# One 8 KB gather for u and v, a 12-slot ring, weights by groups of four

## The chip, the cores and the metric

The kernel runs on one core of a Trainium2 chip. The metric is the device time of one execution in microseconds; the median of three runs of the kernel before is 1998.31 us (1996.56 to 1998.66).

## The reference

Two layers, each a token mixer followed by a PEER block, on 256 tokens of width 1024, all in float32. The token mixer is an input projection, two causal branches (attention and retention), gates and an output projection. The PEER block retrieves, for every token and each of 8 heads, 16 of 16,384 experts by product keys:

```python
def one_chunk(xc):                       # 128 tokens at a time
    q = jnp.einsum('ld,de->le', xc, w_query).reshape(L, PEER_HEADS, 2, PEER_KEY_DIM // 2)
    s = jnp.einsum('lhpd,pkd->lhpk', q, sub_keys)
    s_top, i_top = lax.top_k(s, PEER_TOPK)
    cand_s = s_top[:, :, 0, :, None] + s_top[:, :, 1, None, :]        # 16 x 16 pairs
    cand_i = i_top[:, :, 0, :, None] * PEER_N_KEYS + i_top[:, :, 1, None, :]
    fin_s, fin_pos = lax.top_k(cand_s, PEER_TOPK)
    fin_i = jnp.take_along_axis(cand_i, fin_pos, axis=-1)
    g = jax.nn.softmax(fin_s, axis=-1)
    u = expert_u[fin_i]                                               # 1024 floats per expert
    h = jax.nn.gelu(jnp.einsum('ld,lhkd->lhk', xc, u))
    v = expert_v[fin_i]
    return jnp.einsum('lhk,lhkd->ld', g * h, v)
x = layer_norm(DN_ALPHA * x + token_mixer(x), ln1_g, ln1_b)
x = layer_norm(DN_ALPHA * x + peer_ffn(x), ln2_g, ln2_b)
```

## The kernel before

Tokens lie on the 128 partitions, so a layer has 2 x 8 = 16 pairs of a token chunk and a head (called heads below), and each head gathers 16 rows of u and 16 rows of v. One gather is one indirect DMA on the GpSimd queue: 128 rows of 4 KB, one to a partition. VectorE selects the experts of head h+1 (`select`), then forms the 16 dot products of head h with the u rows (`dots`) and its 16 weights (`weights`). ScalarE turns each weight into a diagonal matrix, and TensorE sums the weighted v rows into PSUM (`sum_head`), after all queries and scores of the layer. GpSimd takes the indices of head h+1 into one of three buffers and then issues u gathers of head h+1 alternately with v gathers of head h. The u rows and the v rows have a ring of 8 slots each.

Of the kernel before, what the change touches and what calls it, by code (L numbers as in the profile page):

```python
# [23 lines left out]
R32 = mybir.dt.float32r  # L24
# [46 lines left out]
U_RING = 8  # L71
DIAGS = 4
# [4 lines left out]
FIRST_EXP = 7  # L77
IDX_BUFS = 3
assert (HEADS - 1) % IDX_BUFS == 0
# [57 lines left out]
def build(nc, x, w_in, w_moba_out, w_ret_out, w_out, ln1_g, ln1_b, peer_w_query, peer_sub_keys,  # L137
          peer_u, peer_v, ln2_g, ln2_b, consts, out):
    ctx = ExitStack()
    with ctx:  # L140
# [6 lines left out]

        const_sb = sb("const_sb", N_CONST)
        w_ring = sb("w_ring", W_RING * UNIT)
        arena = sb("arena", 2 * U_RING * D)  # L150
        x_sb = sb("x_sb", NT * D)
        merged_sb = sb("merged_sb", KD * SEQ)
        x_hi = sb("x_hi", KD * SEQ, R32)
        x_lo = sb("x_lo", KD * SEQ, R32)
        g_hi = sb("g_hi", G_RING * GRANULE, R32)
        g_lo = sb("g_lo", G_RING * GRANULE, R32)
# [5 lines left out]
        small = sb("small", 512)  # L162

# [12 lines left out]
        def cut(whole, sizes):  # L176
            at, parts = 0, []
            for s in sizes:
# [5 lines left out]
        gr, gT, va, vr, p0, p1, pT0, pT1 = cut(  # L184
            arena, (NT * D, 2 * KD * SEQ, NT * 512, NT * D, MH * P, MH * SEQ, MH * SEQ, MH * P))

        wo = [h.rearrange("p (k n) -> p k n", k=KD)
              for h in cut(arena, (NT * D + 2 * KD * SEQ, UNIT, UNIT))[1:]]
# [24 lines left out]
        qT_ring, key_T, diags, cur, cur2, cand, cand2, onehot = cut(  # L213
            y_sb, (2 * SEQ, 2 * NKEY, DIAGS * P, 2 * NKEY, 2 * NKEY, NSEL * NSEL, NSEL * NSEL, 2 * NSEL * NSEL))
        qT_ring = qT_ring.rearrange("p (r s) -> p r s", r=2)
        key_T = key_T.rearrange("p (q k) -> p q k", q=2)
        diags = diags.rearrange("p (r s) -> p r s", r=DIAGS)
# [3 lines left out]
        u_rows = arena[:, 0:U_RING * D].rearrange("p (r n) -> p r n", r=U_RING)  # L221
        v_rows = arena[:, U_RING * D:].rearrange("p (r n) -> p r n", r=U_RING)

        (negmax, rsum, rinv, stats, mv, nv, ny, nt, lbase, top, tidxf, fs, posf, picked, gexp, gsum, ginv, gh, hd,
         hx, hth, wts) = cut(small, (16, 16, 16, 48, 16, 8, 8, 8, 1, 32, 32, 16, 32, 32, 16, 1, 1, 16, 16, 16, 16, 16))
# [7 lines left out]
        tidx, pos, pos2, idx_next, *idx = cut(ints, (32, 16, 32, 16) + (NSEL,) * IDX_BUFS)  # L233
# [5 lines left out]
        acc = banks[:, 4:6, :]  # L239
# [5 lines left out]
        def a_bank(*name):  # L245
            return banks[:, 4 + A_FILLS.index(name) % 4, :]
# [23 lines left out]
        idx_taken = sem("idx_taken")  # L270
        idx_moved = sem("idx_moved")
# [6 lines left out]
        u_in = [sem(f"u_arrived{s}") for s in range(U_RING)]  # L278
        v_in = [sem(f"v_arrived{s}") for s in range(U_RING)]
        u_used = sem("u_used")  # L280
        v_used = sem("v_used")
        acc_free = sem("acc_free")
        out_done = sem("out_done")

        u_flat = peer_u.rearrange("l e d -> (l e) d")
        v_flat = peer_v.rearrange("l e d -> (l e) d")
# [34 lines left out]
        def _(sp):  # L321
            sp.dma_start(xs, x[0].rearrange("(t p) n -> p t n", p=P)).then_inc(const_in, 16)
            sp.dma_start(ident, consts[:, 0:P]).then_inc(const_in, 16)
            with sp.Fori(0, DEPTH) as l:

                sp.wait_ge(v_used, l * HEADS * NSEL + 1)
# [75 lines left out]
        def _(pe):  # L402
            pe.sem_inc(w_used, N_WHOLE)
            pe.sem_inc(v_used, U_RING)
            pe.wait_ge(const_in, 32)
            with pe.Fori(0, DEPTH) as l:
# [201 lines left out]
                for t in range(NT):  # L608
                    for hf in range(2):
                        bank = d_start("mix", hf, t)  # L610
                        pe.wait_ge(wo_in[hf], 16 * l + 16)
                        for k in range(KD):
                            last = pe.matmul(bank, mergedT[:, k, t * P:(t + 1) * P], wo[hf][:, k, :],  # L613
                                             start=(k == 0), stop=(k == KD - 1))
                        last.then_inc(d_full, 1)

                def x1_transposes(t):
                    pe.wait_ge(ln1_done, l * NT + t + 1)
                    for g in range(2):
                        bank = a_start("x1T", t, g)  # L620
# [6 lines left out]
                nq, ns = 2 + len(QUERY_STEPS), len(QUERY_STEPS)  # L627
                x1_transposes(0)
                keys = keys_sb[:, :].rearrange("p (q d) -> p q d", q=2)
                pe.wait_ge(keys_in, 16 * l + 16)  # L630
                for q in range(2):
                    pe.wait_ge(q_used, l * nq + q + 1)
                    pe.transpose(banks[:, q, 0:NKEY], keys[:, q, :], ident).then_inc(q_full, 1)

                def queries(n):
# [3 lines left out]
                    pe.wait_ge(q_used, l * nq + 2 + n + 1)  # L639
# [4 lines left out]
                    if hp % 4 == 3 and chunks[-1] == NT - 1:  # L644
                        pe.wait_ge(q_full, l * nq + 2 + n + 1)
                        pe.sem_inc(w_used, 1)

                def head_scores(n):
                    hp, chunks = QUERY_STEPS[n]
                    pe.wait_ge(q_used, l * nq + 2 + n + 3)  # L650
                    pe.wait_ge(s_used, l * (ns + 2) + n + 1)
                    for c in chunks:
                        last = pe.matmul(banks[:, 2 + n % 2, c * NKEY:(c + 1) * NKEY],  # L653
# [4 lines left out]
                for n, (hp, chunks) in enumerate(QUERY_STEPS):  # L658
                    if n == 4:
                        x1_transposes(1)  # L660
                    queries(n)
                    if n == 1:
                        d_ready("mix", 1, 1)
                    if n >= 1:
                        head_scores(n - 1)
                head_scores(ns - 1)


                for c in range(NT):
                    pe.wait_ge(acc_free, l * NT + c + 1)  # L670
                    for hf in range(2):
                        pe.matmul(acc[:, hf, :], alpha_i, xs[:, c, hf * BLK:(hf + 1) * BLK], start=True, stop=False)

                    def sum_head(i, closes=False):
                        for j in range(NSEL):
                            pe.wait_ge(diag_done, i * NSEL + j + 2)
                            pe.wait_ge(v_in[j % U_RING], i * (16 * NSEL // U_RING) + 16 * (j // U_RING + 1))
                            for hf in range(2):
# [535 lines left out]
```

## Time and profile before

| what | value |
|---|---|
| median of three runs | 1998.31 us |
| span of the profiled execution | 1997.3 us |
| PE busy | 1637.1 us (82%) |
| DVE busy | 1144.4 us (57%) |
| ACT busy | 435.8 us (22%) |
| POOL busy | 1266.0 us (63%) |
| gathers, queue q0 | 536.94 MB in 147456 packets, 67.9% of 16 engines |
| all DMA | 637.85 MB, mean 319 GB/s |

In 40 equal slices of the span, the busy share of the DMA engines in tenths and the rate are:

```profile
DMA  6346429799999999999944373379999999999996
GB/s 234 128 168 229 154 80 363 294 410 394 410 410 409 369 395 410 410 410 410 382 145 148 127 256 127 138 305 361 407 410 409 409 410 363 410 410 410 410 409 246
```

A slice is 50 us. Busy time is counted over the whole span, so it mixes the mixer stages (slices 1 to 6 and 21 to 26, about) with the expert stages (the others). PE is TensorE, DVE VectorE, ACT ScalarE, POOL GpSimd.

### The profile page before, as it was taken

The page shows a single profiled execution, that of the slowest core. Times are in us where ns is not written, and L with a number is a line of the kernel's source. Part 1 is how long each engine was busy: PE and PEld are TensorE (multiplying, and loading weights), DVE is VectorE, ACT ScalarE, POOL GpSimd, SP SyncE. Part 2 cuts the span into 40 slices and gives each one's busy share as a digit, 9 for nine tenths or more (in the row PEclk, how much of TensorE's full clock was granted, in tenths as well). Part 3 has the DMA queues.
Part 4 walks back from the last instruction along what each step waited for, and adds up shares of the span by engine and source line. Part 5 has one row for each costly group of instructions (what it writes and reads, how often), then busy time and mean ns, then how long its engine had stood idle before and what let it go on. Part 6 is the DMA issues. An engine that isn't in the chain of part 4 may idle for free.

```text
span 1997.3 us, 22232 instructions
## 1 busy us (share of the span) xinstructions
PE 1637.1 (82%) x5572; PEld 894.0 (45%) x5572; DVE 1144.4 (57%) x2833; ACT 435.8 (22%) x998; POOL 1266.0 (63%) x1180
## 2 busy tenths in 40 slices
PE   6999999777777777777879999997777777777777
PEld 5789867222222222222367897762222222222223
DVE  2315264776677776675233252747667777667742
ACT  3443211111111111111135441121111111111111
POOL 5666315577777677777466563237777776777773
PEclk9899999999999999999989999999999999999999
DMA  6346429799999999999944373379999999999996
GB/s 234 128 168 229 154 80 363 294 410 394 410 410 409 369 395 410 410 410 410 382 145 148 127 256 127 138 305 361 407 410 409 409 410 363 410 410 410 410 409 246
DMA packets 194809, 637.85 MB, mean 319 GB/s; under 512 B 17328, under 2 KB 17968, under 8 KB 194608
## 3 DMA queue, kind: packets, MB, share of 16 engines
q0 software_dynamic: 147456, 536.94, 67.9%
q1 hardware_dynamic: 45984, 94.70, 13.1%
q10 hardware_dynamic: 1296, 5.32, 0.7%
q8 instruction: 36, 0.59, 0.1%
q14 instruction: 37, 0.30, 0.0%
HBM read 635.84 MB, written 1.05 MB: 319 GB/s over the span
## 4 chain that ended last, share of the span: by engine, by line
PE 35%; issue 17%; POOL 16%; DMA 16%; DVE 12%; DVEq 2%; ACT 1%; POOLq 1%; ACTq 0%; SPq 0%; PEldq 0%
PE banks L448 17%; POOL arena L367 8%; POOL arena L360 8%; DMA arena<-in_peer_u,ints 7%; DMA arena<-in_peer_v,ints 6%; PE banks L679 6%; PE banks L641 5%; DVE arena L1105 4%; PE banks L613 3%; DVEq L861 2%; DMA w_ring<-in_peer_w_query 2%; PE banks L588 1%; PE banks L432 1%; DVE small L1093 1%; PE banks L653 1%
## 5 line engine op out<-in xcount | busy, mean ns | idle before, releaser
L679 PE MATMUL banks<-arena,y_sb 128*128 128x512 f32 x2048 | 993.4, 612 | 287.3 <-DMA arena<-in_peer_v,ints 280.5
L1105 DVE CUSTOM_DVE_ANT_0 arena<-arena,banks 128x1024 f32<-128x1024 f32 x512 | 609.2, 1219 | 325.8 <-DMA arena<-in_peer_u,ints 324.7
L679 PEld LDWEIGHTS banks<-arena,y_sb 128*128 128x128 f32 x2048 | 353.9, 190 | 927.9 <-ACT y_sb L831 423.6
L360 POOL DMA_INDIRECT arena<-in_peer_u,ints x512 | 485.6, 948 | 246.7 <-issue 122.2
L367 POOL DMA_INDIRECT arena<-in_peer_v,ints x512 | 482.9, 943 | 169.8 <-issue 135.5
L385 POOL TENSOR_TENSOR g_lo<-w_ring,g_hi 128x1024 fp32r<-128x1024 f32 x120 | 290.7, 2429 | 186.1 <-ACT g_hi L727 185.3
L831 ACT ACTIVATE y_sb<-const_sb,small 128x128 f32<-128x128 f32 x512 | 194.6, 398 | 801.5 <-PE banks L679 800.6
L727 ACT ACTIVATE g_hi<-w_ring 128x1024 fp32r<-128x1024 f32 x120 | 126.8, 1066 | 204.1 <-PE banks L448 197.4
L641 PE MATMUL banks<-merged_sb,w_ring 128*128 128x256 f32 (+1 forms) x640 | 123.0, 347 | 8.2 <-DMA w_ring<-in_peer_w_query 6.2
L448 PE MATMUL banks<-g_hi,x_hi 128*128 128x512 f32 x288 | 117.0, 406 | 13.2 <-DVE x_lo L930 12.7
L448 PE MATMUL banks<-g_lo,x_hi 128*128 128x512 f32 x288 | 115.7, 402 | 0.0
L448 PE MATMUL banks<-g_hi,x_lo 128*128 128x512 f32 x288 | 115.4, 401 | 0.0
L641 PEld LDWEIGHTS banks<-merged_sb,w_ring 128*128 128x128 f32 x640 | 104.1, 196 | 19.5 <-DMA w_ring<-in_peer_w_query 6.6
L448 PE MATMUL banks<-x_hi,g_hi 128*128 128x256 f32 x384 | 109.1, 284 | 1.0 <-PE banks L588 1.0
L448 PE MATMUL banks<-x_lo,g_hi 128*128 128x256 f32 x384 | 108.7, 283 | 0.0
L448 PE MATMUL banks<-x_hi,g_lo 128*128 128x256 f32 x384 | 108.7, 283 | 0.0
L448 PEld LDWEIGHTS banks<-x_hi,g_hi 128*128 128x128 f32 x384 | 73.7, 192 | 2.0 <-issue 1.8
L375 POOL COPY ints<-ints 128x16 uint32<-128x16 uint32 x32 | 6.6, 206 | 106.5 <-DVE ints L1098 106.4
L448 PEld LDWEIGHTS banks<-x_lo,g_hi 128*128 128x128 f32 x384 | 73.7, 192 | 0.0
L448 PEld LDWEIGHTS banks<-x_hi,g_lo 128*128 128x128 f32 x384 | 73.7, 192 | 0.0
L448 PEld LDWEIGHTS banks<-g_hi,x_hi 128*128 128x128 f32 x288 | 56.5, 196 | 27.5 <-issue 15.8
L826 ACT ACTIVATE small<-small 128x16 f32<-128x16 f32 x32 | 6.9, 217 | 263.8 <-DVE small L1118 263.3
(125 smaller groups left out, 1193.8 us busy)
## 6 DMA issues: line engine op xcount, KB each, us to landing
w_ring<-in_w_in SPq DMA_DIRECT2D x26, 2048.0 KB, 7.7
w_ring<-in_peer_w_query SPq DMA_DIRECT2D x8, 2048.0 KB, 9.4
arena<-in_w_out SPq DMA_DIRECT2D x4, 2048.0 KB, 12.8
w_ring<-in_w_ret_out SPq DMA_DIRECT2D x4, 2048.0 KB, 7.7
arena<-in_peer_u,ints POOLq DMA_INDIRECT x512, 6.6
arena<-in_peer_v,ints POOLq DMA_INDIRECT x512, 6.6
w_ring<-in_w_moba_out SPq DMA_DIRECT2D x2, 2048.0 KB, 9.0
lnp_sb<-in_ln_g ACTq DMA_DIRECT2D x4, 512.0 KB, 4.1
```

The lines of the kernel that those rows point to most:

```text
L360: pool.indirect_dma_start(u_rows[:, j % U_RING, :], None, u_flat, bass.IndirectOffsetOnAxis(ap=idx[b][:, j:j + 1], axis=0)).then_inc(u_in[ ...
L367: pool.indirect_dma_start(v_rows[:, j % U_RING, :], None, v_flat, bass.IndirectOffsetOnAxis(ap=idx[b][:, j:j + 1], axis=0)).then_inc(v_in[ ...
L385: pool.tensor_tensor(lo, w, hi.bitcast(F32), ALU.subtract).then_inc(lo_done, 1)
L432: last = pe.transpose(bank[:, c * P:(c + 1) * P], tile, ident)
L448: mm = pe.matmul(bank, x_part[a], w_part[b], start=first and n == 0, stop=last and n == 2)
L613: last = pe.matmul(bank, mergedT[:, k, t * P:(t + 1) * P], wo[hf][:, k, :], start=(k == 0), stop=(k == KD - 1))
L641: last = pe.matmul(banks[:, n % 2, tok], w[:, k, (hp % 4) * P:(hp % 4 + 1) * P], xT[:, k, tok], start=(k == 0), stop=(k == KD - 1))
L679: last = pe.matmul(acc[:, hf, :], diags[:, j % DIAGS, :], v_rows[:, j % U_RING, hf * BLK:(hf + 1) * BLK], start=False, stop=closes and j = ...
L727: act.activation(hi, w, ACT.Copy).then_inc(hi_done, 1)
L831: act.activation(diags[:, j % DIAGS, :], ident, ACT.Copy, scale=wts[:, j:j + 1]).then_inc(diag_done, 1)
L861: dve.drain()
L1105: dve.tensor_tensor_reduce(out=row, in0=row, in1=x_ps, scale=1.0, scalar=0.0, op0=ALU.mult, op1=ALU.add, accum_out=hd[:, j:j + 1]).then_in ...
```

## The change

The host joins u and v to one table, so that one gather brings 128 rows of 8 KB, u in the first half and v in the second. The two rings become one of 12 slots, which shares its memory with mixer buffers. VectorE handles a head in four groups of four rows, and the four parts of the selection of the next head stand between the groups: `select_halves` (copy, first top 8 of each half), `select_pairs` (second top 8, the 16 x 16 sums), `select_final` (top 16 of the sums) and `select_experts` (their expert numbers). The bodies of these parts are the lines of the old `select` in the same order. Indices are written straight to one of three buffers. Tanh, diagonals and v sums go by the same groups. Eight of the 20 query steps stay ahead of the heads; the other 12 stand inside the first six heads. The two token chunks sum into different PSUM banks.

```diff
-U_RING = 8
-DIAGS = 4
+UV_RING = 12
+GROUP = 4
+N_GROUP = NSEL // GROUP
+DIAGS = 2 * GROUP
+N_ROWS = HEADS * NSEL
+SLOT_TURNS = [len(range(s, N_ROWS, UV_RING)) for s in range(UV_RING)]
...
+        uv_rows = arena[:, 0:UV_RING * 2 * D].rearrange("p (r n) -> p r n", n=2 * D)
+        WO_SLOT = UV_RING - 2 * UNIT // (2 * D)
...
-        acc = banks[:, 4:6, :]
+        acc = (banks[:, 4:6, :], banks[:, 2:4, :])
...
-            def u_gather(i, b, j):
-                pool.wait_ge(u_used, i * NSEL + j + 1)
-                pool.sem_inc(order, 1)
-                pool.indirect_dma_start(u_rows[:, j % U_RING, :], None, u_flat,
-                                        bass.IndirectOffsetOnAxis(ap=idx[b][:, j:j + 1], axis=0)
-                                        ).then_inc(u_in[j % U_RING], 16)
-            def v_gather(i, b, j):
-                pool.wait_ge(v_used, i * NSEL + j + 1)
-                pool.sem_inc(order, 1)
-                pool.indirect_dma_start(v_rows[:, j % U_RING, :], None, v_flat,
-                                        bass.IndirectOffsetOnAxis(ap=idx[b][:, j:j + 1], axis=0)
-                                        ).then_inc(v_in[j % U_RING], 16)
-            def take(i, b):
-                pool.wait_ge(sel_done, i + 1)
-                pool.sem_inc(order, 1)
-                pool.tensor_copy(idx[b], idx_next).then_inc(idx_moved, 1)
-                pool.wait_ge(idx_moved, i + 1)
-                pool.sem_inc(idx_taken, 1)
             with pool.Fori(0, DEPTH) as l:
                 for n in range(N_GRAN):
...
                     pool.wait_ge(hi_done, l * N_GRAN + n + 1)
                     pool.sem_inc(order, 1)
                     pool.tensor_tensor(lo, w, hi.bitcast(F32), ALU.subtract).then_inc(lo_done, 1)
-                take(l * HEADS, 0)
-                for j in range(NSEL):
-                    u_gather(l * HEADS, 0, j)
-                with pool.Fori(1, HEADS, IDX_BUFS) as h:
-                    for step in range(IDX_BUFS):
-                        b = (1 + step) % IDX_BUFS
-                        i = l * HEADS + h + step
-                        take(i, b)
-                        for j in range(NSEL):
-                            u_gather(i, b, j)
-                            v_gather(i - 1, (b - 1) % IDX_BUFS, j)
-                for j in range(NSEL):
-                    v_gather(l * HEADS + HEADS - 1, (HEADS - 1) % IDX_BUFS, j)
+                for h in range(HEADS):
+                    pool.wait_ge(sel_done, l * HEADS + h + 1)
+                    pool.sem_inc(order, 1)
+                    for j in range(NSEL):
+                        n = h * NSEL + j
+                        if n == WO_SLOT:
+                            pool.wait_ge(d_full, l * ND + ND)
+                            pool.sem_inc(order, 1)
+                        pool.wait_ge(uv_used, l * N_ROWS + n + 1)
+                        pool.sem_inc(order, 1)
+                        pool.indirect_dma_start(uv_rows[:, n % UV_RING, :], None, uv_flat,
+                                                bass.IndirectOffsetOnAxis(ap=idx[h % IDX_BUFS][:, j:j + 1], axis=0)
+                                                ).then_inc(uv_in[n % UV_RING], 16)
...
+                def query_pair(n):
                     queries(n)
-                    if n == 1:
-                        d_ready("mix", 1, 1)
-                    if n >= 1:
-                        head_scores(n - 1)
-                head_scores(ns - 1)
-                for c in range(NT):
-                    pe.wait_ge(acc_free, l * NT + c + 1)
-                    for hf in range(2):
-                        pe.matmul(acc[:, hf, :], alpha_i, xs[:, c, hf * BLK:(hf + 1) * BLK], start=True, stop=False)
-                    def sum_head(i, closes=False):
-                        for j in range(NSEL):
-                            pe.wait_ge(diag_done, i * NSEL + j + 2)
-                            pe.wait_ge(v_in[j % U_RING], i * (16 * NSEL // U_RING) + 16 * (j // U_RING + 1))
-                            for hf in range(2):
-                                last = pe.matmul(acc[:, hf, :], diags[:, j % DIAGS, :],
-                                                 v_rows[:, j % U_RING, hf * BLK:(hf + 1) * BLK],
-                                                 start=False, stop=closes and j == NSEL - 1)
-                            last.then_inc(v_used, 1)
-                    with pe.Fori(c * PH, (c + 1) * PH - 1) as h:
-                        sum_head(l * HEADS + h)
-                    sum_head(l * HEADS + (c + 1) * PH - 1, closes=True)
+                    queries(n + 1)
+                    head_scores(n)
+                    head_scores(n + 1)
+                mix(0, 0)
+                mix(0, 1)
+                mix(1, 0)
+                x1_transposes(0)
+                keys = keys_sb[:, :].rearrange("p (q d) -> p q d", q=2)
+                pe.wait_ge(keys_in, 16 * l + 16)
+                for q in range(2):
+                    pe.transpose(banks[:, q, 0:NKEY], keys[:, q, :], ident).then_inc(q_full, 1)
+                query_pair(0)
+                mix(1, 1)
+                query_pair(2)
+                x1_transposes(1)
+                query_pair(4)
+                query_pair(6)
+                def weighted_rows(h, g):
+                    c = h // PH
+                    for j in range(g * GROUP, (g + 1) * GROUP):
+                        n = h * NSEL + j
+                        pe.wait_ge(diag_done, l * N_ROWS + n + 1)
+                        for hf in range(2):
+                            last = pe.matmul(acc[c][:, hf, :], diags[:, n % DIAGS, :],
+                                             uv_rows[:, n % UV_RING, D + hf * BLK:D + (hf + 1) * BLK],
+                                             start=False, stop=(h % PH == PH - 1 and j == NSEL - 1))
+                        last.then_inc(uv_used, 1)
+                for h in range(HEADS):
+                    if h % PH == 0:
+                        c = h // PH
+                        for hf in range(2):
+                            pe.matmul(acc[c][:, hf, :], alpha_i, xs[:, c, hf * BLK:(hf + 1) * BLK],
+                                      start=True, stop=False)
+                    n = EARLY + 2 * h
+                    weighted_rows(h, 0)
+                    if n < NS:
+                        queries(n)
+                    weighted_rows(h, 1)
+                    if n < NS:
+                        head_scores(n)
+                        queries(n + 1)
+                    weighted_rows(h, 2)
+                    if n < NS:
+                        head_scores(n + 1)
+                    weighted_rows(h, 3)
...
-                def final_exp(i):
-                    act.wait_ge(sel_done, i + 1)
+                         banks[:, n % 2, SEQ:2 * SEQ].rearrange("p (c k) -> p c k", c=NT)[:, cs, :], s_used)
+                def query_pair_out(n):
+                    query_out(n)
+                    query_out(n + 1)
+                    scores_out(n)
+                    scores_out(n + 1)
+                def final_exp(h):
+                    act.wait_ge(sel_done, l * HEADS + h + 1)
                     act.activation(gexp, fs, ACT.Exp, bias=negmax[:, 0:1], accum_out=gsum).then_inc(fexp_done, 1)
-                def tanh_of(i):
-                    act.wait_ge(pre_done, i + 1)
-                    act.activation(hth, hx, ACT.Tanh, scale=GELU_C).then_inc(tanh_done, 1)
-                def diagonals(i):
-                    for j in range(NSEL):
-                        act.wait_ge(v_used, i * NSEL + j + 1 + U_RING - DIAGS)
-                        act.activation(diags[:, j % DIAGS, :], ident, ACT.Copy,
+                def tanh_of(h, g):
+                    cols = slice(g * GROUP, (g + 1) * GROUP)
+                    act.wait_ge(pre_done, (l * HEADS + h) * N_GROUP + g + 1)
+                    act.activation(hth[:, cols], hx[:, cols], ACT.Tanh, scale=GELU_C).then_inc(tanh_done, 1)
+                def diagonals(h, g):
+                    act.wait_ge(wts_done, (l * HEADS + h) * N_GROUP + g + 1)
+                    for j in range(g * GROUP, (g + 1) * GROUP):
+                        n = h * NSEL + j
+                        act.wait_ge(uv_used, l * N_ROWS + n + 1 + UV_RING - DIAGS)
+                        act.activation(diags[:, n % DIAGS, :], ident, ACT.Copy,
                                        scale=wts[:, j:j + 1]).then_inc(diag_done, 1)
...
+                for h in range(HEADS):
+                    n = EARLY + 2 * h
+                    for g in range(N_GROUP):
+                        tanh_of(h, g)
+                        if g == N_GROUP - 1 and h < HEADS - 1:
+                            final_exp(h + 1)
+                        diagonals(h, g)
+                        if g == 1 and n < NS:
+                            query_out(n)
+                        if g == 2 and n < NS:
+                            scores_out(n)
+                            query_out(n + 1)
+                        if g == 3 and n < NS:
+                            scores_out(n + 1)
...
+                    dve.tensor_tensor(idx[h % IDX_BUFS], picked[:, 0, :], picked[:, 1, :],
+                                      ALU.add).then_inc(sel_done, 1)
+                def dots(h, g):
+                    for j in range(g * GROUP, (g + 1) * GROUP):
+                        n = h * NSEL + j
+                        s = n % UV_RING
+                        dve.wait_ge(uv_in[s], l * 16 * SLOT_TURNS[s] + 16 * (n // UV_RING + 1))
+                        row = uv_rows[:, s, 0:D]
                         dve.tensor_tensor_reduce(out=row, in0=row, in1=x_ps, scale=1.0, scalar=0.0, op0=ALU.mult,
-                                                 op1=ALU.add, accum_out=hd[:, j:j + 1]).then_inc(u_used, 1)
-                    settle()
-                def weights(i):
-                    dve.tensor_tensor(hx, hd, hd, ALU.mult)
-                    dve.wait_ge(fexp_done, i + 2)
+                                                 op1=ALU.add, accum_out=hd[:, j:j + 1])
+                    settle()
+                def gates(h):
+                    dve.wait_ge(fexp_done, l * HEADS + h + 1)
                     dve.reciprocal(ginv, gsum)
                     settle()
-                    dve.tensor_scalar(hx, hx, GELU_A, 1.0, ALU.mult, ALU.add)
-                    dve.tensor_scalar(gh, gexp, ginv, 0.5, ALU.mult, ALU.mult)
-                    settle()
-                    dve.tensor_tensor(hx, hx, hd, ALU.mult).then_inc(pre_done, 1)
-                    dve.tensor_tensor(gh, gh, hd, ALU.mult)
-                    settle()
-                    dve.wait_ge(tanh_done, i + 1)
-                    dve.wait_ge(diag_done, i * NSEL + 1)
-                    dve.scalar_tensor_tensor(wts, hth, 1.0, gh, ALU.add, ALU.mult).then_inc(wts_done, 1)
+                    dve.tensor_scalar(gq, gexp, ginv, 0.5, ALU.mult, ALU.mult)
+                    settle()
+                def before_tanh(g):
+                    c = slice(g * GROUP, (g + 1) * GROUP)
+                    dve.scalar_tensor_tensor(hx[:, c], hd[:, c], GELU_A, hd[:, c], ALU.mult, ALU.mult)
+                    dve.tensor_tensor(gh[:, c], gq[:, c], hd[:, c], ALU.mult)
+                    settle()
+                    dve.scalar_tensor_tensor(hx[:, c], hx[:, c], 1.0, hd[:, c], ALU.add,
+                                             ALU.mult).then_inc(pre_done, 1)
+                def weights(h, g):
+                    c = slice(g * GROUP, (g + 1) * GROUP)
+                    dve.wait_ge(tanh_done, (l * HEADS + h) * N_GROUP + g + 1)
+                    dve.scalar_tensor_tensor(wts[:, c], hth[:, c], 1.0, gh[:, c], ALU.add,
+                                             ALU.mult).then_inc(wts_done, 1)
                 def dot_operand(c):
...
                 def second_norm(c):
                     dve.wait_ge(lnp_in, 64 * l + 64)
-                    dve.wait_ge(v_used, (l * HEADS + (c + 1) * PH) * NSEL + U_RING)
+                    dve.wait_ge(uv_used, l * N_ROWS + (c + 1) * PH * NSEL + UV_RING)
                     for hf in range(2):
-                        dve.bn_stats(stats[:, hf, :], acc[:, hf, :])
+                        dve.bn_stats(stats[:, hf, :], acc[c][:, hf, :])
                     settle()
                     dve.bn_aggr(mv[:, 0, :], stats[:, 0:2, :])
                     rsqrt(1, EPS, 1.0)
                     o = xs[:, c, :]
-                    dve.scalar_tensor_tensor(o, acc.rearrange("p a n -> p (a n)"), mv[:, 0, 0:1], lnp[:, 0, :],
-                                             ALU.subtract, ALU.mult).then_inc(acc_free, 1)
+                    dve.scalar_tensor_tensor(o, acc[c].rearrange("p a n -> p (a n)"), mv[:, 0, 0:1], lnp[:, 0, :],
+                                             ALU.subtract, ALU.mult)
                     settle()
                     dve.scalar_tensor_tensor(o, o, ny[:, 0:1], lnp[:, 1, :], ALU.mult, ALU.add).then_inc(ln2_done, 1)
-                base = l * HEADS
-                select(base, 0, fresh=4)
-                dve.wait_ge(a_used, l * NA + NA + 4)
-                dot_operand(0)
-                select(base + 1, 1, fresh=6)
-                dots(base)
-                weights(base)
-                with dve.Fori(1, PH) as h:
-                    select(base + h + 1, h + 1, fresh=2 * h + 10)
-                    dots(base + h)
-                    weights(base + h)
-                dot_operand(1)
-                select(base + PH + 1, PH + 1)
-                dots(base + PH)
-                weights(base + PH)
-                second_norm(0)
-                with dve.Fori(PH + 1, HEADS - 1) as h:
-                    select(base + h + 1, h + 1)
-                    dots(base + h)
-                    weights(base + h)
-                dots(base + HEADS - 1)
-                weights(base + HEADS - 1)
+                    settle()
+                residual(0, 0)
+                residual(0, 1)
+                first_norm(0)
+                residual(1, 0)
+                select_halves(0)
+                select_pairs()
+                select_final()
+                select_experts(0)
+                residual(1, 1)
+                first_norm(1)
+                for h in range(HEADS):
+                    if h % PH == 0:
+                        dot_operand(h // PH)
+                    more = h + 1 < HEADS
+                    dots(h, 0)
+                    gates(h)
+                    before_tanh(0)
+                    if more:
+                        select_halves(h + 1)
+                    weights(h, 0)
+                    dots(h, 1)
+                    before_tanh(1)
+                    if more:
+                        select_pairs()
+                    weights(h, 1)
+                    if h == PH:
+                        second_norm(0)
+                    dots(h, 2)
+                    before_tanh(2)
+                    if more:
+                        select_final()
+                    weights(h, 2)
+                    dots(h, 3)
+                    before_tanh(3)
+                    if more:
+                        select_experts(h + 1)
+                    weights(h, 3)
                 second_norm(1)
```

## Rows read from the trace of the kernel before

**Rows 1.** Windows: us, busy time of each engine (instructions), PE clock, DMA share, GB/s

```profile
345.00:350.00 5.00, 4.18 (x15) 2.25 (x16) 2.04 (x12) 2.94 (x10) 0.00 (x0) 1.00 0.01 6
355.00:360.00 5.00, 5.00 (x13) 2.17 (x12) 4.65 (x10) 1.20 (x3) 0.01 (x1) 1.00 0.00 0
360.00:365.00 5.00, 2.66 (x7) 0.87 (x5) 5.00 (x11) 0.80 (x2) 3.78 (x5) 1.00 0.61 190
...
500.00:600.00 100.00, 76.54 (x157) 26.54 (x158) 69.50 (x197) 16.21 (x48) 73.96 (x81) 1.00 1.03 410
```

**Rows 2.** Timeline of DVE in one head: start, duration, instruction, idle before it

```profile
720.51 1.22 DVE L1105 CUSTOM_DVE_ANT_0 arena<-arena,banks 128x1024 f32<-128x1024 f32 x1 [1.34 <-DMA arena<-in_peer_u,ints]
...
730.33 0.17 DVE L1080 TENSOR_SCALAR ints<-ints 128x16 uint32<-128x16 uint32 x1
...
733.65 0.18 DVE L1098 TENSOR_TENSOR ints<-small 128x16 uint32<-128x16 f32 x1
```

**Rows 3.** Timeline of POOL where the gathers of layer 0 resume

```profile
359.99 0.94 POOL L360 DMA_INDIRECT arena<-in_peer_u,ints  x1 [26.07 <-PE banks L679]
```

More of the change, by code:

```diff
@@ L145, in sem @@
             return ctx.enter_context(nc.semaphore(name))
+        with ExitStack() as shared:
+            x_hi, x_lo, g_hi, g_lo = [
+                shared.enter_context(nc.sbuf_tensor(name, [P, cols], R32))
+                for name, cols in (("x_hi", KD * SEQ), ("x_lo", KD * SEQ), ("g_hi", G_RING * GRANULE),
+                                   ("g_lo", G_RING * GRANULE))]
+        R32_COLS = 2 * KD * SEQ + 2 * G_RING * GRANULE
+        arena = sb("arena", 25 * D)
         const_sb = sb("const_sb", N_CONST)
         w_ring = sb("w_ring", W_RING * UNIT)
-        arena = sb("arena", 2 * U_RING * D)
         x_sb = sb("x_sb", NT * D)
         merged_sb = sb("merged_sb", KD * SEQ)
[L153 to L156, printed above, removed]
         qk_sb = sb("qk_sb", 4 * 4 * SEQ)
@@ L162, in build @@
         small = sb("small", 512)
+        diag_sb = sb("diag_sb", DIAGS * P)
         def const(name):
@@ L182, in cut @@
             return parts
-        gr, gT, va, vr, p0, p1, pT0, pT1 = cut(
-            arena, (NT * D, 2 * KD * SEQ, NT * 512, NT * D, MH * P, MH * SEQ, MH * SEQ, MH * P))
+        _, gr, gT, va, vr, p0, p1, pT0, pT1 = cut(
+            arena, (R32_COLS, NT * D, 2 * KD * SEQ, NT * 512, NT * D, MH * P, MH * SEQ, MH * SEQ, MH * P))
+        uv_rows = arena[:, 0:UV_RING * 2 * D].rearrange("p (r n) -> p r n", n=2 * D)
+        WO_SLOT = UV_RING - 2 * UNIT // (2 * D)
         wo = [h.rearrange("p (k n) -> p k n", k=KD)
-              for h in cut(arena, (NT * D + 2 * KD * SEQ, UNIT, UNIT))[1:]]
+              for h in cut(arena, (WO_SLOT * 2 * D, UNIT, UNIT))[1:]]
         va = va.rearrange("p (t n) -> p t n", t=NT)
@@ L220, in build @@
         onehot4 = onehot.rearrange("p (q k a) -> p q k a", q=2, a=NSEL)
[L221 to L225, printed above, removed]
+        (negmax, rsum, rinv, stats, mv, nv, ny, nt, lbase, top, tidxf, fs, posf, picked, gexp, gsum, ginv, gq, gh, hd,
+         hx, hth, wts) = cut(small, (16, 16, 16, 48, 16, 8, 8, 8, 1, 32, 32, 16, 32, 32, 16, 1, 1, 16, 16, 16, 16, 16,
+                                     16))
         stats = stats.rearrange("p (n c) -> p n c", c=6)
@@ L277, in build @@
         diag_done = sem("diag_done")
[L278 to L282, printed above, removed]
+        uv_in = [sem(f"uv_arrived{s}") for s in range(UV_RING)]
+        uv_used = sem("uv_used")
         out_done = sem("out_done")
-        u_flat = peer_u.rearrange("l e d -> (l e) d")
-        v_flat = peer_v.rearrange("l e d -> (l e) d")
+        uv_flat = peer_uv.rearrange("l e d -> (l e) d")
         def unit(kind, n):
@@ L607, in _, with mix @@
                 d_ready("br", 1, 1, 1)
-                for t in range(NT):
-                    for hf in range(2):
[L610 to L615, printed above, removed]
+                def mix(t, hf):
+                    bank = d_start("mix", hf, t)
+                    pe.wait_ge(wo_in[hf], 16 * l + 16)
+                    for k in range(KD):
+                        last = pe.matmul(bank, mergedT[:, k, t * P:(t + 1) * P], wo[hf][:, k, :],
+                                         start=(k == 0), stop=(k == KD - 1))
+                    last.then_inc(d_full, 1)
                 def x1_transposes(t):
@@ L619, in x1_transposes @@
                     for g in range(2):
-                        bank = a_start("x1T", t, g)
+                        if t == 0:
+                            bank = a_start("x1T", t, g)
+                        else:
+                            a_ready("x1T", 0, g)
+                            bank = a_bank("x1T", t, g)
                         transposes([xs[:, t, (4 * g + c) * P:(4 * g + c + 1) * P] for c in range(4)],
@@ L623, in x1_transposes @@
                     a_ready("x1T", t, 1)
[L627 to L633, printed above, removed]
                 def queries(n):
@@ L649, in head_scores @@
                     hp, chunks = QUERY_STEPS[n]
-                    pe.wait_ge(q_used, l * nq + 2 + n + 3)
-                    pe.wait_ge(s_used, l * (ns + 2) + n + 1)
+                    pe.wait_ge(q_used, l * NQ + 2 + n + 1)
                     for c in chunks:
-                        last = pe.matmul(banks[:, 2 + n % 2, c * NKEY:(c + 1) * NKEY],
+                        last = pe.matmul(banks[:, n % 2, SEQ + c * NKEY:SEQ + (c + 1) * NKEY],
                                          qT_ring[:, n % 2, c * P:(c + 1) * P], key_T[:, hp % 2, :],
@@ L795, in _ @@
                 hi_parts(QUARTERS * N_IN, N_GRAN)
-                nq, ns = 2 + len(QUERY_STEPS), len(QUERY_STEPS)
-                transposed("x1T", xT, 0)
-                for q in range(2):
-                    act.wait_ge(q_full, l * nq + q + 1)
-                    copy(key_T[:, q, :], banks[:, q, 0:NKEY], q_used)
                 by_head = scores.rearrange("p (c h k) -> p c h k", c=NT, k=NKEY)
@@ L834, in _ @@
-                for n in range(ns):
-                    if n == 4:
-                        transposed("x1T", xT, 1)
-                        norm_parameters(ln2_g, ln2_b)
-                    query_out(n)
-                    if n >= 1:
-                        scores_out(n - 1)
-                    if n == FIRST_EXP:
-                        final_exp(l * HEADS)
-                scores_out(ns - 1)
-                act.drain().then_inc(s_used, 2)
-                with act.Fori(0, HEADS - 1) as h:
-                    i = l * HEADS + h
-                    tanh_of(i)
-                    act.wait_ge(wts_done, i + 1)
-                    final_exp(i + 1)
-                    diagonals(i)
@@ new lines, in _ @@
+                transposed("x1T", xT, 0)
+                for q in range(2):
+                    act.wait_ge(q_full, l * NQ + q + 1)
+                    copy(key_T[:, q, :], banks[:, q, 0:NKEY], q_used)
+                query_pair_out(0)
+                query_pair_out(2)
+                final_exp(0)
+                transposed("x1T", xT, 1)
+                norm_parameters(ln2_g, ln2_b)
+                query_pair_out(4)
+                query_pair_out(6)
+                for h in range(HEADS):
[12 more added lines that the diff above has]
+                            scores_out(n + 1)
@@ L1025, in _, with residual, first_norm @@
                 dve.wait_ge(lnp_in, 64 * l + 32)
-                for t in range(NT):
-                    for hf in range(2):
-                        o = xs[:, t, hf * BLK:(hf + 1) * BLK]
-                        dve.scalar_tensor_tensor(o, o, 2.0 * ALPHA, d_wait("mix", hf, t), ALU.mult,
-                                                 ALU.add).then_inc(d_used, 1)
-                        settle()
-                        dve.bn_stats(stats[:, hf, :], o)
+                def residual(t, hf):
+                    o = xs[:, t, hf * BLK:(hf + 1) * BLK]
+                    dve.scalar_tensor_tensor(o, o, 2.0 * ALPHA, d_wait("mix", hf, t), ALU.mult,
+                                             ALU.add).then_inc(d_used, 1)
+                    settle()
+                    dve.bn_stats(stats[:, hf, :], o)
+                def first_norm(t):
                     settle()
@@ L1039, in _, with fresh_scores, select_halves @@
                     dve.scalar_tensor_tensor(o, o, ny[:, 0:1], lnp[:, 1, :], ALU.mult, ALU.add).then_inc(ln1_done, 1)
-                settle()
-                def select(i, h, fresh=None):
-                    if fresh is not None:
-                        dve.wait_ge(s_used, l * (len(QUERY_STEPS) + 2) + fresh)
-                    dve.tensor_copy(cur.rearrange("p q k -> p (q k)"), scores[:, bass.ds(h * 2 * NKEY, 2 * NKEY)])
+                    settle()
+                pair = [P, NSEL, NSEL]
+                def fresh_scores(h):
+                    hp = 2 * (h % PH) + 1
+                    n = hp + 4 * (h // PH) if hp < 4 else hp + 4
+                    dve.wait_ge(s_used, l * NS + n + 1)
+                def select_halves(h):
+                    fresh_scores(h)
+                    dve.tensor_copy(cur.rearrange("p q k -> p (q k)"), scores[:, h * 2 * NKEY:(h + 1) * 2 * NKEY])
                     settle()
@@ L1078, in select, with select_experts @@
                     settle()
+                def select_experts(h):
                     dve.tensor_scalar(pos2[:, 0, :], pos, 4, None, ALU.logical_shift_right)
@@ L1096, in select @@
                     settle()
-                    dve.wait_ge(idx_taken, i + 1)
-                    dve.tensor_tensor(idx_next, picked[:, 0, :], picked[:, 1, :], ALU.add).then_inc(sel_done, 1)
-                def dots(i):
-                    for j in range(NSEL):
-                        dve.wait_ge(u_in[j % U_RING], i * (16 * NSEL // U_RING) + 16 * (j // U_RING + 1))
-                        row = u_rows[:, j % U_RING, :]
+                    dve.tensor_tensor(idx[h % IDX_BUFS], picked[:, 0, :], picked[:, 1, :],
+                                      ALU.add).then_inc(sel_done, 1)
```

58 lines of the change are left out of this document (22 added, 36 removed).

## The prediction

> What bounds the expert stage is the transfer of the rows. In mid-stage the DMA engines are full at 410 GB/s while PE is busy 77% and DVE 70% [rows 1], and DVE waits 1.34 us for the next u row before a dot product [rows 2]. The bytes stay the same, so halving the number of gathers relieves GpSimd, which is not the limit. A joined row of 1.05 MB takes 2.56 us at 410 GB/s, a head 41 us. Whether 8 KB packets move faster than 4 KB ones no row shows; I allow 0 to 4%, about 25 us of the 1300 us of gathers.
>
> What the change adds lies on the path. Before, the experts of the next head are chosen before the dots of this one, so GpSimd always has indices. Now their numbers come from select_experts, which stands after the fourth group of dots, and those need the last row of this head. So at every head boundary the queue runs dry: a last dot of 1.22 us, about 0.8 us of drain and small operations, select_experts 3.5 us (730.33 to 733.83) [rows 2], and from issue to first bytes about 2.7 us (issue at 359.99, 190 GB/s over 360 to 365 being 2.3 us of full rate) [rows 1, 3], with semaphores about 9 us. Fifteen boundaries in each of two layers make 270 us. Inside a head a group's slots come free some 18 us after its first row lands, below the 31 us turn of 12 slots, so the ring itself holds.
>
> What it takes away: the pause at the start of the stage, where GpSimd waits 26 us and the DMA engines stand still for about 18 us [rows 1, 3], as queries no longer precede the v sums, and a few us at the end of each stage; 25 us a layer, 50 in all.
>
> Sum: 1998 + 270 - 50 - 25 = 2193 us.
>
> It ends on the other side if 8 KB packets run some 20% faster than 4 KB ones, as DMA time per packet and not bytes would then have been the limit: 1300 us of gathers shrink by 215 and the time is about 1975 us.
>
> I predict 2190 us, with a range of 2110 to 2265. Chances: faster by over 0.2% 0.06, within 0.2% 0.02, slower by over 0.2% 0.92.

## The result and the profile after

The kernel after takes 2227.49 us (median of four runs, 2226.0 to 2228.42) against 1997.43 us for the kernel before in the same comparison. The ratio is 1.1156, with a 95% interval of 1.114 to 1.1171: 230 us slower. Of the four executions of the last kernel told below, one took 3930.62 us where the other three took 1947.41 to 1949.15 us; its ratio goes by those three, and what made the one so long is not known.

First the page of the profile of the kernel after: its slices of 56 us, its gather queue, and the groups of the dot products, of the sums of v rows and of the gathers (total busy, mean ns of one, idle time before them and its main releaser).

```profile
PEclk9999989888878787888889999888988888878887
DMA  6336288788888788778834361888888888877885
GB/s 232 139 133 234 82 359 339 306 329 340 341 343 346 325 336 346 309 305 346 331 133 150 133 219 70 359 341 332 331 332 343 343 336 341 345 324 302 332 334 248
...
q0 software_dynamic: 73728, 536.90, 59.0%
...
L665 PE MATMUL banks<-arena,diag_sb 128*128 128x512 f32 x2048 | 1029.2, 662 | 486.6 <-ACT diag_sb L832 484.8
L1121 DVE CUSTOM_DVE_ANT_0 arena<-arena,banks 128x1024 f32<-128x1024 f32 x512 | 620.1, 1221 | 569.0 <-DMA arena<-in_peer_uv,ints 567.9
L380 POOL DMA_INDIRECT arena<-in_peer_uv,ints x512 | 482.3, 942 | 1202.2 <-PE banks L665 581.3
```

The same groups in the kernel before, where u and v had a gather each:

```profile
L679 PE MATMUL banks<-arena,y_sb 128*128 128x512 f32 x2048 | 993.4, 612 | 287.3 <-DMA arena<-in_peer_v,ints 280.5
L1105 DVE CUSTOM_DVE_ANT_0 arena<-arena,banks 128x1024 f32<-128x1024 f32 x512 | 609.2, 1219 | 325.8 <-DMA arena<-in_peer_u,ints 324.7
L360 POOL DMA_INDIRECT arena<-in_peer_u,ints x512 | 485.6, 948 | 246.7 <-issue 122.2
L367 POOL DMA_INDIRECT arena<-in_peer_v,ints x512 | 482.9, 943 | 169.8 <-issue 135.5
```

The gathered bytes are the same (536.94 MB before, 536.90 MB after), the expert stages no longer run at 410 GB/s but at some 335 GB/s, and all three engines of the stage wait longer. So the DMA engines themselves stood idle. Where, the windows over one head boundary of layer 0 show (the columns are those of rows 1):

```profile
930.00:938.00 8.00, 4.95 (x12) 1.90 (x10) 5.14 (x17) 0.21 (x1) 0.00 (x0) 1.00 1.02 425
938.00:940.00 2.00, 1.22 (x2) 0.53 (x3) 1.95 (x4) 1.28 (x4) 0.00 (x0) 0.85 1.00 418
940.00:942.00 2.00, 2.00 (x4) 0.90 (x3) 1.49 (x3) 0.00 (x0) 0.00 (x0) 0.50 0.93 381
942.00:944.00 2.00, 2.00 (x4) 0.79 (x4) 0.78 (x3) 0.00 (x0) 0.00 (x0) 0.79 0.06 25
944.00:946.00 2.00, 2.00 (x6) 0.95 (x5) 1.70 (x9) 0.21 (x1) 0.00 (x0) 1.00 0.00 0
946.00:948.00 2.00, 1.62 (x4) 0.38 (x2) 1.85 (x5) 0.00 (x0) 0.00 (x0) 1.00 0.00 0
948.00:950.00 2.00, 0.50 (x1) 0.39 (x2) 0.67 (x4) 1.24 (x6) 0.31 (x1) 0.92 0.00 0
950.00:952.00 2.00, 2.00 (x3) 0.67 (x2) 0.00 (x0) 0.33 (x2) 1.56 (x2) 0.50 0.47 78
952.00:954.00 2.00, 2.00 (x5) 0.89 (x4) 0.00 (x0) 0.00 (x0) 1.53 (x2) 0.73 0.89 360
954.00:964.00 10.00, 4.33 (x11) 1.59 (x9) 4.28 (x7) 0.00 (x0) 7.56 (x9) 0.97 1.00 420
```

From about 942 to 951 us next to nothing moves. On both sides of the stop the rate is 418 to 425 GB/s, a little above the 410 of before. VectorE's timeline over the same stretch answers to rows 2: the last dot product of one head, the first and the last operation of `select_experts`, and the first dot product of the next head.

```profile
943.53 1.22 DVE L1121 CUSTOM_DVE_ANT_0 arena<-arena,banks 128x1024 f32<-128x1024 f32 x1 [1.22 <-DMA arena<-in_peer_uv,ints]
...
945.22 0.17 DVE L1094 TENSOR_SCALAR ints<-ints 128x16 uint32<-128x16 uint32 x1
...
948.55 0.17 DVE L1111 TENSOR_TENSOR ints<-small 128x16 uint32<-128x16 f32 x1
...
955.27 1.22 DVE L1121 CUSTOM_DVE_ANT_0 arena<-arena,banks 128x1024 f32<-128x1024 f32 x1 [6.45 <-DMA arena<-in_peer_uv,ints]
```

And GpSimd's timeline, which answers to rows 3: the fourteenth and the last gather of the one head, and the first gathers of the next three.

```profile
925.65 0.93 POOL L380 DMA_INDIRECT arena<-in_peer_uv,ints  x1 [1.09 <-issue]
...
928.77 0.93 POOL L380 DMA_INDIRECT arena<-in_peer_uv,ints  x1 [0.79 <-PE banks L665]
949.69 0.93 POOL L380 DMA_INDIRECT arena<-in_peer_uv,ints  x1 [19.98 <-DVE ints L1111]
...
999.36 0.93 POOL L380 DMA_INDIRECT arena<-in_peer_uv,ints  x1 [19.33 <-DVE ints L1111]
...
1048.90 0.94 POOL L380 DMA_INDIRECT arena<-in_peer_uv,ints  x1 [20.31 <-DVE ints L1111]
```

The last gather of the head is issued at 928.77, and GpSimd then waits 20 us, until the indices of L1111 are written. The first gathers of the heads follow each other by 49.7 and 49.5 us here (49.9 on average from 849.38 to 1048.90). Before, the same distance is read from the copies of the indices, and is 40.7 us:

```profile
797.39 0.21 POOL L375 COPY ints<-ints 128x16 uint32<-128x16 uint32 x1
...
838.13 0.21 POOL L375 COPY ints<-ints 128x16 uint32<-128x16 uint32 x1
```

One more view, the start of the second layer norm of layer 0 in the kernel before and in the kernel after. It marks the end of the first expert stage: 110 us later than before, half of the loss.

```profile
998.23 1.29 DVE L1134 BATCH_NORM_STATS2 small<-banks 128x6 f32<-128x512 f32 x2 [28.43 <-PE banks L679]
```

```profile
1108.30 1.30 DVE L1158 BATCH_NORM_STATS2 small<-banks 128x6 f32<-128x512 f32 x2 [9.44 <-PE banks L665]
```

### The profile page after: what moved, and what is told of

The parts are those of the page before. It is cut to its first block, busy times and chain, and to the rows that moved or that the text cites. A ratio compares the mean times of both kernels' runs of the same rounds, so it can differ in the third digit from the quotient of the medians.

```text
span 2226.6 us, 20989 instructions
## 1 busy us (share of the span) xinstructions
PE 1665.0 (75%) x5572; PEld 969.9 (44%) x5572; DVE 1196.9 (54%) x3185; ACT 422.2 (19%) x1094; POOL 777.0 (35%) x636
## 3 DMA queue, kind: packets, MB, share of 16 engines
q0 software_dynamic: 73728, 536.90, 59.0%
HBM read 635.84 MB, written 1.05 MB: 286 GB/s over the span
## 4 chain that ended last, share of the span: by engine, by line
PE 38%; DMA 32%; DVE 13%; issue 8%; POOL 4%; DVEq 2%; ACT 1%; POOLq 0%; ACTq 0%; SPq 0%
DMA arena<-in_peer_uv,ints 32%; PE banks L432 16%; PE banks L665 15%; POOL arena L380 4%; DVE arena L1121 4%; PE banks L622 3%; DVEq L866 2%; PE banks L597 1%; PE banks L572 1%; PE banks L416 1%; DVE small L1107 1%; DVE ints L1062 1%; ACT diag_sb L832 1%; DVE y_sb L1063 1%; DVE y_sb L1104 1%
## 5 line engine op out<-in xcount | busy, mean ns | idle before, releaser
L665 PE MATMUL banks<-arena,diag_sb 128*128 128x512 f32 x2048 | 1029.2, 662 | 486.6 <-ACT diag_sb L832 484.8
L1121 DVE CUSTOM_DVE_ANT_0 arena<-arena,banks 128x1024 f32<-128x1024 f32 x512 | 620.1, 1221 | 569.0 <-DMA arena<-in_peer_uv,ints 567.9
L380 POOL DMA_INDIRECT arena<-in_peer_uv,ints x512 | 482.3, 942 | 1202.2 <-PE banks L665 581.3
L665 PEld LDWEIGHTS banks<-arena,diag_sb 128*128 128x128 f32 x2048 | 427.3, 213 | 1067.2 <-ACT diag_sb L832 554.5
L824 ACT ACTIVATE small<-small 128x4 f32<-128x4 f32 x128 | 26.4, 206 | 1020.8 <-DVE small L1139 1020.8
L832 ACT ACTIVATE diag_sb<-const_sb,small 128x128 f32<-128x128 f32 x512 | 163.1, 389 | 193.7 <-DVE small L1146 191.9
L432 PEld LDWEIGHTS banks<-g_lo,x_hi 128*128 128x128 f32 x288 | 56.5, 196 | 11.7
L432 PEld LDWEIGHTS banks<-g_hi,x_lo 128*128 128x128 f32 x288 | 56.2, 195 | 12.2
```

The costliest lines, as they stand in the source:

```text
L380: pool.indirect_dma_start(uv_rows[:, n % UV_RING, :], None, uv_flat, bass.IndirectOffsetOnAxis(ap=idx[h % IDX_BUFS][:, j:j + 1], axis=0)). ...
L432: mm = pe.matmul(bank, x_part[a], w_part[b], start=first and n == 0, stop=last and n == 2)
L665: last = pe.matmul(acc[c][:, hf, :], diags[:, n % DIAGS, :], uv_rows[:, n % UV_RING, D + hf * BLK:D + (hf + 1) * BLK], start=False, stop=( ...
L824: act.activation(hth[:, cols], hx[:, cols], ACT.Tanh, scale=GELU_C).then_inc(tanh_done, 1)
L832: act.activation(diags[:, n % DIAGS, :], ident, ACT.Copy, scale=wts[:, j:j + 1]).then_inc(diag_done, 1)
L1121: dve.tensor_tensor_reduce(out=row, in0=row, in1=x_ps, scale=1.0, scalar=0.0, op0=ALU.mult, op1=ALU.add, accum_out=hd[:, j:j + 1])
```

## The experiments

Two theories were set against each other. By the first, the indices of the next head come too late, as `select_experts` stands behind the last group of dots. By its rival, the 12 slots of the ring come free too late, because a slot is now held until its v half has been summed; GpSimd's 581.3 us of idle time before L380 that the page puts down to PE speak for it. On a gap that comes back on the engine that should be full, the Trainium skill ("Perfetto Trace Analysis", Optimization Strategy) says that it can mean too little SBUF or PSUM for the next tile, and names the buffer count; this would be the rival. The four kernels below are the kernel after with one edit each.

### The experts chosen before the last dots

```diff
-                    dots(h, 3)
-                    before_tanh(3)
                     if more:
                         select_experts(h + 1)
+                    dots(h, 3)
+                    before_tanh(3)
                     weights(h, 3)
```

> Theory (indices come too late): the four rows of the last group, about 9.9 us of transfer, now cover select_experts (3.5 us) and the issue of the next gather. The stop of the DMA engines at a head boundary, now about 10 us, falls to 1 or 2 us; 30 boundaries give back about 255 us, so about 1970 us (1945 to 2000), which is just under the kernel before. Rival (the 12 slots come free too late, as GpSimd's 581 us of waits on PE suggest): the order of VectorE's work before the last dots doesn't free a slot earlier, so the time stays near 2227 us, above 2200.

Measured: 2017.08 us (2013.9 to 2018.34), ratio to before 1.0094 (1.0077 to 1.0111). Moving one block of VectorE work over another gives back 210 us of the 230. The stop has shrunk, but to more than I expected. Windows over one boundary of this kernel:

```profile
770.00:772.00 2.00, 2.00 (x3) 0.72 (x3) 1.77 (x5) 0.37 (x2) 0.00 (x0) 0.50 0.97 406
772.00:774.00 2.00, 2.00 (x4) 0.70 (x3) 1.93 (x5) 0.00 (x0) 0.64 (x1) 0.50 0.13 53
774.00:776.00 2.00, 2.00 (x5) 0.88 (x4) 2.00 (x5) 0.00 (x0) 1.39 (x3) 0.66 0.59 106
776.00:778.00 2.00, 2.00 (x6) 0.91 (x5) 1.58 (x6) 0.37 (x3) 1.70 (x2) 1.00 0.90 377
```

From 772 to 776 us, 53 and 106 GB/s are moved instead of some 420, a loss of about 3.2 us where 1 to 2 were expected. The first gathers of two heads are issued at 773.36 and 816.75, 43.4 us apart. The direction is that of the first theory, but the time lies 17 us above the expected range, and the kernel is still 0.9% slower than the one before instead of just faster; the rival's number (above 2200) is far off.

### The experts worked out twice

```diff
                     if more:
+                        select_experts(h + 1, last=False)
                         select_experts(h + 1)
```

With `last=False` all of the part runs but its last operation, the write of the indices.

> The expert numbers of the next head are worked out twice in the same place. Theory (indices come too late): every one of the 30 boundaries grows by the repeated part, 3.4 us, so 2227 + 102 = 2329 us (2315 to 2345). Rival (slots): only the last group's slots come free 3.4 us later, which are asked for eight rows on, so under 30 us is added.

Measured: 2319.74 us (2317.36 to 2322.11), ratio 1.1606 (1.1583 to 1.1629). That is 92.3 us above the kernel after, 3.1 us for each of 30 boundaries: VectorE work at this place is paid nearly one for one in time. At the boundary read in this kernel's trace the repeated part takes 3.3 us, from its first operation to the first of the second pass:

```profile
766.76 0.17 DVE L1094 TENSOR_SCALAR ints<-ints 128x16 uint32<-128x16 uint32 x1
...
770.08 0.17 DVE L1094 TENSOR_SCALAR ints<-ints 128x16 uint32<-128x16 uint32 x1
```

### A ring of 10 slots

```diff
-UV_RING = 12
+UV_RING = 10
...
-        WO_SLOT = UV_RING - 2 * UNIT // (2 * D)
+        WO_SLOT = 8
```

The second edit leaves the output weights of the mixer where they lay in the shared memory.

> Ten slots instead of twelve. Theory (indices come too late): GpSimd asks for a used slot well ahead of need, within a head the DMA engines stay full or nearly so, and the boundary stays as it is: 2227 us, at most 30 us more. Rival (slots are the limit): the rate follows the number of slots, so the 50 us of a head grow towards 60 us and the time by some 200 to 320 us.

Measured: 2225.65 us (2223.44 to 2230.53), ratio 1.1132 (1.1113 to 1.115), against 1.1156 (1.114 to 1.1171) with 12 slots: no slower. Windows of this kernel inside a head and at its end:

```profile
810.00:820.00 10.00, 0.23 (x1) 0.23 (x2) 6.75 (x24) 0.89 (x4) 2.08 (x3) 0.61 1.01 427
820.00:830.00 10.00, 10.00 (x17) 4.21 (x18) 7.58 (x22) 2.08 (x8) 3.01 (x3) 0.70 1.01 422
830.00:838.00 8.00, 6.82 (x16) 2.66 (x14) 5.19 (x17) 0.21 (x1) 2.81 (x3) 1.00 1.02 423
840.00:850.00 10.00, 8.38 (x16) 3.16 (x15) 7.20 (x22) 1.06 (x6) 0.00 (x0) 0.85 0.30 124
```

The DMA engines stay full within the head with two slots fewer, and stop at its end as before. The rival falls. GpSimd's wait on PE is a wait ahead of need: while it waits, gathers it has already issued keep the engines full.

### The selection one group earlier

```diff
                         select_halves(h + 1)
+                        select_pairs()
...
                     before_tanh(1)
                     if more:
-                        select_pairs()
+                        select_final()
...
                     before_tanh(2)
                     if more:
-                        select_final()
+                        select_experts(h + 1)
                     weights(h, 2)
                     dots(h, 3)
                     before_tanh(3)
-                    if more:
-                        select_experts(h + 1)
                     weights(h, 3)
```

> Every part of the next head's selection that can move goes one group earlier, so that the indices are there before the last group's dots begin. Theory (indices come too late): no stop is left at 30 boundaries; 16 rows at the rate inside a head, about 2.47 us each, make 39.6 us instead of 50.0, so 2227 - 312 = 1915 us (1900 to 1950), some 4% below the kernel before. Rival (slots): above 2200 us.

Measured: 1948.28 us, ratio 0.9748 (0.9728 to 0.9767). The whole loss is gone, and the rest of the change turns out to be worth 50 us. The first gathers of two heads, and windows before and after the second of them (789.27) was issued:

```profile
748.17 0.94 POOL L380 DMA_INDIRECT arena<-in_peer_uv,ints  x1 [8.10 <-DVE ints L1111]
...
789.27 0.94 POOL L380 DMA_INDIRECT arena<-in_peer_uv,ints  x1 [8.15 <-DVE ints L1111]
```

```profile
776.00:778.00 2.00, 2.00 (x6) 0.83 (x5) 1.71 (x7) 0.09 (x1) 0.94 (x1) 1.00 1.01 422
790.00:792.00 2.00, 2.00 (x6) 0.88 (x5) 1.82 (x4) 0.00 (x0) 1.39 (x3) 1.00 0.73 201
792.00:794.00 2.00, 2.00 (x6) 0.95 (x5) 0.96 (x1) 0.00 (x0) 1.62 (x2) 1.00 0.96 397
```

A head takes 41.1 us, not the 39.6 expected: GpSimd still waits 8 us for the indices, and a dip of about 1 us is left (201 GB/s from 790 to 792). Over all 30 boundaries the first gathers are 41.9 us apart here and 51.2 us apart in the kernel after; 30 times the difference is 278 us, and the two kernels are 279 us apart. The heads run at about the pace of before (40.7 us), and the 50 us come from elsewhere, from the start and the end of the stages. The first gather of layer 0 in the kernel before:

```profile
292.80 1.12 POOL L360 DMA_INDIRECT arena<-in_peer_u,ints  x1 [3.44 <-issue]
```

And in this kernel the first gather, the stretch in which the DMA engines of the kernel before stood still, and the start of the second layer norm of layer 0:

```profile
280.99 1.08 POOL L380 DMA_INDIRECT arena<-in_peer_uv,ints  x1 [46.23 <-issue]
...
340.00:350.00 10.00, 5.71 (x14) 2.25 (x12) 6.79 (x29) 0.21 (x1) 3.89 (x5) 0.89 1.02 424
350.00:360.00 10.00, 9.14 (x18) 4.17 (x19) 9.16 (x26) 2.77 (x9) 2.81 (x3) 0.77 1.01 419
...
970.89 1.30 DVE L1158 BATCH_NORM_STATS2 small<-banks 128x6 f32<-128x512 f32 x2 [9.54 <-PE banks L665]
```

## Why the prediction was right, and which terms were off

**Main cause: the indices of the next head come too late.** The kernel after takes 2227.49 us against 1997.43 us because the DMA engines, which set the pace of the expert stages, stand still for about 10 us between two heads. The work that turns the top 16 into expert numbers (`select_experts`, 3.5 us) stands behind the last four dot products of the head before, which need that head's last gathered row. So no gather of the next head can be issued until all of this head's rows have landed. At one boundary of the trace the rate falls from 418 GB/s to next to nothing from about 942 to 951 us and returns to 420. With that one block moved ahead of the last four dot products, the kernel took 2017.08 us; with every part of the selection a group of rows earlier (the early selection below), 1948.28 us; with the block run twice in its place, 2319.74 us.

**The limit was named rightly.** The prediction held that the transfer of the rows, not GpSimd, bounds the stage. Halving the gathers took GpSimd's busy time from 1266.0 to 777.0 us of the whole kernel, and bought nothing by itself: with the early selection, where the stop is nearly gone, a head takes 41.1 us against 40.7 us before.

**The stop was forecast at 9 us for each of 30 boundaries, 270 us; it was 10 us, about 300.** This is the term that was mis-sized. Measured at one boundary: the last dot product starts at 943.53, `select_experts` at 945.22, the indices are written at 948.7, the gather is issued at 949.69, and the rate is back to 360 GB/s in the window from 952 us. What the windows from 940 to 954 us fall short of 420 GB/s is 10.0 us of transfer. The forecast gave a last dot and small operations 2.0 us, `select_experts` 3.5, issue to first bytes 2.7, and all semaphores 0.8. The trace has 1.7 us, 3.5 us and 2.2 us (up to full rate) for the first three. But from the last bytes to the start of the last dot 1.6 us are lost, and from the written indices to the gather's issue 1.0 us: 2.6 us where 0.8 were allowed. That the stop exists, where it comes from and that it is paid at every boundary was forecast rightly.

**The faster packets, 25 us, came about as forecast, within the heads.** The distance between heads grew from 40.7 to 49.9 us, by 9.2 us and not by the 10.0 of the stop: the other 0.8 us, some 25 us over the heads, are gained in transfer. The rate says the same, 418 to 425 GB/s against 410, and so does the queue, which spent 0.590 x 2226.6 x 16 / 65536 = 0.321 us of an engine on 8 KB, against 2 x 0.679 x 1997.3 x 16 / 131072 = 0.331 us before, 3% less. The forecast was the middle of an allowed 0 to 4%, with no row behind it, so its fit is in part luck.

**The pause at the start and the tail at the end were forecast at 50 us together.** Thirty times 9.2 us is 276 us; taking 230 from it leaves 46 us gained elsewhere, and the kernel with the early selection measures nearly the same thing, 50 us faster than before with nearly equal heads. In layer 0 of that kernel the first gather is issued at 280.99 us instead of 292.80, the stretch from 340 to 360 us, in which the DMA engines of the kernel before had stood still for most of the time, runs at 419 to 424 GB/s, and the stage ends at 970.89 instead of 998.23 us, 27 us earlier. So the total of this term was right, its make-up only in part: the prediction named the pause of 18 us and "a few us" at the end, and not the first gather, 12 us earlier. How the 27 us divide is not shown. From the last dot product to the norm it took 30 us before (968 to 998 us), as v rows were still gathered then, and 12 us after (1096.65 to 1108.30 us). These 18 us are no gain of their own: before, the last u rows had been gathered ahead of the last v rows, so the last dot product came early, and and the 12 us of the first gather, the 18 of the pause and these 18 would be more than the 27.

In sum the stop at its measured size gives 1998 + 300 - 50 - 25 = 2223 us. The 30 us of the stop are nearly all of what 2193 lacked; the last 4 us are the 46 us that remain for the start and the end, in place of 50.

**The strongest case for the other side needed 8 KB rows to run 20% faster than 4 KB ones.** They run 3% faster. Its sum was also wrong: it took 215 us off 2193, in which 25 us had already been taken off for faster packets. Without counting them twice it gives 1998 + 270 - 50 - 215 = 2003 us and not 1975, so even 20% would not have made the kernel faster. The Trainium skill ("DMA: Bandwidth & Descriptors", Where 436 GB/s comes from) puts the ceiling of the fabric at 435 GB/s, and the traces agree: with 410 GB/s on 4 KB rows and at most 427 GB/s on 8 KB rows over windows of 8 to 10 us, no such gain was to be had.

**The ring was judged rightly.** The prediction said that slots come free some 18 us after the first row of a group lands, well below the 31 us in which 12 rows are moved. With 10 slots in place of 12 the kernel took 2225.65 us, as fast as with 12, and within a head the DMA engines still ran at 422 to 427 GB/s. That GpSimd's idle time is mostly put down to the v sums on PE (581.3 us) is therefore no evidence of a small ring. A bubble that repeats is taken by the Trainium skill ("Perfetto Trace Analysis", Optimization Strategy) as a possible sign of too few buffers; here the trace does not bear that out, and the late index explains it.

**In the experiments two sizes were off.** With the expert numbers worked out ahead of the last four dot products I expected the stop to shrink to 1 or 2 us and the time to be about 1970 us; about 3.2 us of transfer were still lost at the boundary seen, a head took 43.4 us, and the time was 2017.08 us. The four rows of the last group cover 9.9 us, but VectorE needs the final top 16 and the expert numbers in this time, and issue and start of the transfer come on top. With the selection a whole group earlier I expected 39.6 us for a head and 1915 us, and measured 41.1 us and 1948.28 us.

## What to carry to other kernels

When a gather's indices are computed on the engine that also consumes the gathered rows, ask where the next indices stand in that engine's order: they must be ready, with the time from issue to first bytes added, before the last row of the present batch lands. Splitting such work into groups to fill waits is sound only if its last part is not behind the last wait. A producer's long wait for buffers is harmless as long as the transfer queue is full meanwhile; look at the rate in windows of 2 us before making a ring larger.

## What the runs showed of the hardware

- 8 KB rows gathered by indirect DMA moved at 418 to 425 GB/s, 4 KB rows at 410 GB/s. One indirect DMA cost GpSimd 0.94 us in both cases, for 0.52 MB or 1.05 MB.
- The granted clock of TensorE fell to 0.50 (1.2 of 2.4 GHz) in windows after the engine had waited for diagonals, and the mean of a v matmul rose from 612 to 662 ns. Within the heads this cost nothing visible: the kernel with the early selection also has windows at 0.50 (770 to 774 us) while the DMA engines run at 422 to 430 GB/s. At the end of a stage, where only v sums are left, it does cost: the last 16 matmuls of layer 0 ran in part at the low clock (0.50 from 1101 to 1103 us) and took 8.83 us in the kernel after, and an earlier group of 16, run at 1.00, took 7.13 us in the kernel with the early selection.

```profile
1099.43 8.83 PE L665 MATMUL banks<-arena,diag_sb 128*128 128x512 f32 x16 [4.36 <-ACT diag_sb L832]
```

```profile
949.28 7.13 PE L665 MATMUL banks<-arena,diag_sb 128*128 128x512 f32 x16 [2.20 <-ACT diag_sb L832]
```
